# A doubling for a triangular inverse that carries L times the inverse instead of the inverse itself

## What was changed

XR is split into Xr and Rt. The doubling carries Rt alone: `x_mm` multiplies P with Rt only (128 columns a matrix for 256, one PSUM bank a group for two), ScalarE copies one bank a group and level, and VectorE copies none. The first product, of the 2 x 2 blocks, has Rt alone too, so GpSimd no longer fills X with the identity. After the last level VectorE makes X as identity plus the product, in one add of 128 x 512 a group (`inverse`). The last level's product had 128 columns before, and has them after.

```diff
-            def xr_evac(it, lev, g):
-
-                for b in range(2 - g):
-                    act.wait_ge(sem("x_mm"), (it * (NLEV + 1) + lev) * 4 + 2 * g + b + 1)
-                    act.activation(XR[:, 4 * g + 2 * b:4 * g + 2 * b + 2, :, :].rearrange("p a b c -> p (a b c)"), ps[:, 2 * g + b, :], ACT.Copy).then_inc(sem("xr"), 1)
+            def rt_evac(it, lev, g):
+
+                act.wait_ge(sem("x_mm"), (it * (NLEV + 1) + lev) * 2 + g + 1)
+                act.activation(Rt[:, G4[g], :].rearrange("p a b -> p (a b)"), ps[:, 2 * g, :], ACT.Copy).then_inc(sem("rt"), 1)
...
                 for lev in range(NLEV):
-                    for g in range(2):
-                        xr_evac(it, lev + 1, g)
+                    for g in range(2 if lev < NLEV - 1 else 0):
+                        rt_evac(it, lev + 1, g)
...
-            def xr_evac(it, lev, g):
-
-                dve.wait_ge(sem("x_mm"), (it * (NLEV + 1) + lev) * 4 + 2 * g + 2)
-                dve.tensor_copy(XR[:, 4 * g + 2:4 * g + 4, :, :].rearrange("p a b c -> p (a b c)"), ps[:, 2 * g + 1, :]).then_inc(sem("xr_b"), 1)
+            def inverse(it, g):
+
+                dve.wait_ge(sem("x_mm"), (it * (NLEV + 1) + NLEV) * 2 + g + 1)
+                dve.tensor_tensor(Xr[:, G4[g], :], quad(2 * g), bc(ident, 4), ALU.add).then_inc(sem("xr"), 1)
...
-                xr_evac(it, 0, 1)
                 for lev in range(NLEV):
                     if lev < NLEV - 1:
                         joint(lev + 1, 0)
+                    else:
+                        inverse(it, 0)
                     chain_s(pi, lev)
                     if lev < NLEV - 1:
                         joint(lev + 1, 1)
-                    xr_evac(it, lev + 1, 1)
+                    else:
+                        inverse(it, 1)
...
-                    pool.tensor_copy(Xr[:, G4[g], :], bc(ident, 4)).then_inc(sem("xi"), 1)
...
-                def x_mm(g, lhsT, parts=2):
+                def x_mm(g, lhsT, start=False):
                     for n, q in enumerate(range(4 * g, 4 * g + 4)):
-                        last = mm(pairs(g)[:, n, 0:parts, :].rearrange("p w c -> p (w c)"), lhsT[:, q, :], XR[:, q, 0:parts, :].rearrange("p w c -> p (w c)"), start=False)
-                        if n % 2:
-                            last.then_inc(sem("x_mm"), 1)
+                        last = mm(ps[:, 2 * g, n * P:(n + 1) * P], lhsT[:, q, :], Rt[:, q, :], start=(start and n == 0))
+                    last.then_inc(sem("x_mm"), 1)
...
-                    pe.wait_ge(sem("xr"), (it * (NLEV + 1) + lev) * 3 + 2 + g)
-                    need(pe, "xr_b", it * (NLEV + 1) + lev + g)
+                    pe.wait_ge(sem("rt"), (it * NLEV + lev) * 2 + g + 1)
                     if lev < NLEV - 1:
                         r_mm(g, Pm[lev])
-                        x_mm(g, Pm[lev])
-                    else:
-                        x_mm(g, Pm[lev], parts=1)
+                    x_mm(g, Pm[lev])
```

More of the change, by code:

```diff
@@ L178, in build @@
         pend = [at(f"pend{i}", 67.875 + 0.03125 * i, [P, NCH]) for i in range(3)]
-        Lm, Km0, Tr0, XR, Er, Xf = row(72, 0, 100, ("Lm", [P, NQ, P]), ("Km0", [P, NQ, P]), ("Tr0", [P, NQ, P], F32R),
-            ("XR", [P, NQ, 2, P], F32R), ("Er", [P, NQ, P], F32R), ("Xf", [P, NQ, P]))
-        Xr, Rt = XR[:, :, 0, :], XR[:, :, 1, :]
+        Lm, Km0, Tr0, Xr, Rt, Er, Xf = row(72, 0, 100, ("Lm", [P, NQ, P]), ("Km0", [P, NQ, P]), ("Tr0", [P, NQ, P], F32R),
+            ("Xr", [P, NQ, P], F32R), ("Rt", [P, NQ, P], F32R), ("Er", [P, NQ, P], F32R), ("Xf", [P, NQ, P]))
         Pm = row(12, 0, 36, *[(f"Pm{lev}", [P, NQ, P], F32R) for lev in range(NLEV)])
@@ L216, in quad @@
             return ps[:, bank, :].rearrange("p (a b) -> p a b", b=P)
-        def pairs(g):
-            return ps[:, 2 * g:2 * g + 2, :].rearrange("p b (n w c) -> p (b n) w c", n=2, w=2)
         def firsts(t, lev):
@@ L489, in inverse_turned @@
                     act.wait_ge(sem("t_mm"), pi * 2 + g + 1)
-                    act.activation(Tr[pi % 2][:, G4[g], :], pairs(g)[:, :, 1, :], ACT.Copy).then_inc(sem("tr"), 1)
+                    act.activation(Tr[pi % 2][:, G4[g], :], quad(2 * g + 1), ACT.Copy).then_inc(sem("tr"), 1)
                 def l_turned(g):
                     act.wait_ge(sem("lt_mm"), it * 2 + g + 1)
-                    act.activation(Rt[:, G4[g], :], pairs(g)[:, :, 1, :], ACT.Copy).then_inc(sem("lt"), 1)
+                    act.activation(Rt[:, G4[g], :], quad(2 * g), ACT.Copy).then_inc(sem("lt"), 1)
                 def w_evac(cp):
@@ L541, in _ @@
                 turned(it, 2)
-                xr_evac(it, 0, 0)
+                rt_evac(it, 0, 0)
                 turned(it, 3)
-                xr_evac(it, 0, 1)
+                rt_evac(it, 0, 1)
                 if it == 0:
@@ L1083, in _ @@
                     pool.tensor_tensor(Tr[par][:, qs, :], Tr[par][:, qs, :].bitcast(F32), bc(ident, 2), ALU.add).then_inc(sem("t0"), 1)
-                for g in range(2):
-                    need(pool, "xf", (it - 1) * 2 + g + 1)
-                    need(pool, "fix_mm", (it - 1) * 2 + g + 1)
-                    pool.tensor_copy(Xr[:, G4[g], :], bc(ident, 4)).then_inc(sem("xi"), 1)
                 if it == 0:
@@ L1335, in miss @@
                 def miss(g):
-                    pe.wait_ge(sem("xr"), (pi * (NLEV + 1) + NLEV) * 3 + 2 + g)
-                    pe.wait_ge(sem("xr_b"), pi * (NLEV + 1) + NLEV + g)
+                    pe.wait_ge(sem("xr"), pi * 2 + g + 1)
                     pe.wait_ge(sem("xs"), pi + 1)
@@ L1343, in miss @@
                     for n, q in enumerate(range(4 * g, 4 * g + 4)):
-                        last = mm(pairs(g)[:, n, 1, :], Xr[:, q, :], ident_r[:, :], start=(n % 2 == 0))
+                        last = mm(ps[:, 2 * g + 1, n * P:(n + 1) * P], Xr[:, q, :], ident_r[:, :], start=(n == 0))
                     last.then_inc(sem("t_mm"), 1)
@@ L1381, in lt_mm @@
                     for n, q in enumerate(range(4 * g, 4 * g + 4)):
-                        last = pe.transpose(pairs(g)[:, n, 1, :], Lm[:, q, :], ident)
+                        last = pe.transpose(ps[:, 2 * g, n * P:(n + 1) * P], Lm[:, q, :], ident)
                     last.then_inc(sem("lt_mm"), 1)
@@ L1415, in first_blocks @@
                         pe.wait_ge(sem("o_ev"), QCH)
[L1416 to L1422, removed]
+                    r_mm(g, Tr[par], start=True)
+                    x_mm(g, Tr[par], start=True)
                 def double(lev, g):
                     pe.wait_ge(sem("pm"), (it * NLEV + lev) * 2 + g + 1)
-                    pe.wait_ge(sem("xr"), (it * (NLEV + 1) + lev) * 3 + 2 + g)
-                    need(pe, "xr_b", it * (NLEV + 1) + lev + g)
+                    pe.wait_ge(sem("rt"), (it * NLEV + lev) * 2 + g + 1)
                     if lev < NLEV - 1:
                         r_mm(g, Pm[lev])
-                        x_mm(g, Pm[lev])
-                    else:
-                        x_mm(g, Pm[lev], parts=1)
+                    x_mm(g, Pm[lev])
                 def rows_of_pair(lev):
```

## The program it belongs to

```
def step(state, inp):
    r_t, w_t, k_t, v_t, a_t, b_t = inp
    sa = einsum('bhvk,bhk->bhv', state, a_t)
    state = state * w_t + sa * b_t + v_t * k_t      # outer products
    return state, einsum('bhvk,bhk->bhv', state, r_t)
```

## Baseline

| | before |
|---|---|
| time, median of 3 runs | 654.51 us (654.12 to 655.05) |
| profiled execution, slowest core's span | 654.1 us |
| spans of the 8 cores | 651.7 to 654.1 us |
| TensorE busy | 610.0 us, 93% |
| VectorE busy | 436.8 us, 67% |
| ScalarE busy | 327.0 us, 50% |
| copies into XR by ScalarE, 128 x 512 (L467) | 144, 78.9 us, 597 ns each |
| copies into XR by VectorE, 128 x 512 (L845) | 48, 32.8 us, 684 ns each |
| stretch of the doublings | 203.8 to 474.3 us |
| TensorE busy in 307 to 342 us (one unit) | 34.65 of 35.00 us, granted clock 1.00 |
| VectorE, ScalarE busy in the same stretch | 24.01, 22.16 us |

### Profiler output for the unedited kernel

How to read it: one execution, slowest core, us unless ns; L and a number is a source line. 1 busy time by engine, 2 the same in 40 slices (tenths; PEclk the granted TensorE clock), 3 DMA queues, 4 the chain that set the end, 5 groups by cost and what they waited for, 6 DMA issues and landing times.

```text
span 654.1 us, 10781 instructions; the slowest of 8 cores (651.7 to 654.1 us)
## 1 busy us (share of the span) xinstructions
PE 610.0 (93%) x4055; PEld 522.0 (80%) x4055; DVE 436.8 (67%) x874; ACT 327.0 (50%) x603; POOL 195.4 (30%) x155
## 2 busy tenths in 40 slices
PE   0699999999878999999999999999998899999997
PEld 0598888889747788877878788887887799999995
DVE  2897777744688767866687667674652437777775
ACT  4565111113748676685748667664631453333331
POOL 0300213110237252534335133533000054334441
PEclk9869999999967999999999999999999988888887
DMA  8995698954100010000100010000205399999300
GB/s 238 345 337 160 193 292 300 275 182 156 51 0 1 10 66 1 2 9 1 66 2 1 1 65 2 2 1 2 98 1 193 122 315 341 334 346 348 126 1 32
DMA packets 16546, 82.02 MB, mean 125 GB/s; under 512 B 1648, under 2 KB 2416, under 8 KB 13680
## 3 DMA queue, kind: packets, MB, share of 16 engines
q1 hardware_dynamic: 16496, 81.34, 37.8%
HBM read 80.81 MB, written 0.52 MB: 124 GB/s over the span
## 4 chain that ended last, share of the span: by engine, by line
PE 86%; DVE 5%; ACT 3%; DMA 3%; issue 1%; SPq 1%; DVEq 0%; ACTq 0%
PE ps L1110 82%; DMA adas<-adaw 3%; PE ps L1192 2%; PE ps L1382 1%; DVE sh L838 1%; SPq L254 0%; ACT L557 0%; PE ps L1253 0%; DVE sm L800 0%; SPq L260 0%; DVE sm L806 0%; DVE sb_s L793 0%; ACT XR L467 0%; DVE pe__109 L817 0%; SPq L272 0%
## 5 line engine op out<-in xcount | busy, mean ns | idle before, releaser
L1110 PEld LDWEIGHTS ps<-h,slot 128*128 128x128 f32 x704 | 96.1, 218 | 3.5 <-issue 1.7
L1110 PE MATMUL ps<-h,slot 128*128 128x130 f32 x704 | 96.5, 304 | 1.5 <-DVE h L992 1.5
L1104 POOL TENSOR_TENSOR dlo<-slot,dhi 128x1024 fp32r<-128x1024 f32 x22 | 52.0, 2364 | 133.4 <-ACT dhi L597 133.4
L467 ACT ACTIVATE XR<-ps 128x512 fp32r<-128x512 f32 x144 | 78.9, 597 | 11.2 <-PE ps L1110 9.3
L644 DVE SCALAR_TENSOR_TENSOR junk<-adat,cond 128x1024 f32<-128x1024 f32 x40 | 60.9, 1522 | 18.0 <-DMA adat<-adaw 16.2
L876 DVE TENSOR_TENSOR Pm<-ps,con 128x256 fp32r<-128x256 f32 x80 | 33.6, 422 | 39.1 <-PE ps L1110 38.2
L838 DVE SCALAR_TENSOR_TENSOR sh<-sh,pend,ps 64x64 f32<-64x64 f32 x128 | 35.6, 278 | 35.1 <-PE ps L1110 32.9
L1083 POOL TENSOR_TENSOR Tr<-Tr,con 128x256 fp32r<-128x256 f32 x32 | 23.2, 726 | 114.7 <-DVE Tr L888 114.7
L1110 PE MATMUL ps<-XR,Pm 128*128 128x256 f32 (+1 forms) x320 | 55.7, 297 | 0.0
L1036 POOL TENSOR_TENSOR wlo<-wraw,whi 128x1024 fp32r<-128x1024 f32 x9 | 23.8, 2651 | 99.9 <-ACT whi L344 99.9
L602 ACT ACTIVATE gu<-ps,vec 128x128 f32<-128x128 f32 x44 | 17.8, 454 | 57.8 <-PE ps L1110 57.8
(11 more groups left out here) (237 smaller groups left out, 1350.8 us busy)
## 6 DMA issues: line engine op xcount, KB each, us to landing
slot<-wffn SPq DMA_DIRECT2D x22, 1536.0 KB, 20.6
adat<-adaw SPq DMA_DIRECT2D x40, 512.0 KB, 7.6
wring<-wown SPq DMA_DIRECT2D x5, 1024.0 KB, 6.7
wraw<-wpre SPq DMA_DIRECT2D x9, 512.0 KB, 6.4
X<-xF SPq DMA_DIRECT2D x4, 1024.0 KB, 12.5
adas<-adaw SPq DMA_DIRECT2D x8, 512.0 KB, 14.9
wo<-wout SPq DMA_DIRECT2D x4, 1024.0 KB, 5.9
con<-consts SPq DMA_DIRECT2D x1, 736.0 KB, 10.9
```

The costliest lines, as they stand in the source:

```text
L467: act.activation(XR[:, 4 * g + 2 * b:4 * g + 2 * b + 2, :, :].rearrange("p a b c -> p (a b c)"), ps[:, 2 * g + b, :], ACT.Copy).then_inc(s ...
L1104: pool.tensor_tensor(dlo[:, f % 4, :], slots[f % RING][:, 2 * D:], dhi[:, f % 4, :].bitcast(F32), ALU.subtract).then_inc(sem("dlo"), 1)
L1110: return pe.matmul(dst, lhsT, rhs, start=start, stop=stop, skip_group_check=True)
```

## Forecast, written ahead of the run

TensorE was taken as the limit in the changed stage, its sequence almost without gaps. The terms summed as 654.5 - 4.0 + 1.6 - 0.5 = 651.6 us, with a range of 648.4 to 655.2 us in 8 cases of 10.

## Measured

New time over old: 1.0495, so slower.

The changed kernel takes 688.6 us (median of 5, 681.96 to 694.27) against 654.62 us (654.12 to 655.51) for the kernel before: ratio 1.0495, 95% interval 1.0428 to 1.0563. It is 5% slower. Its profiled execution took 681.96 us, the slowest core's span is 680.2 us. Some executions of any kernel here run slower with cores of one die at a lower clock, so ratios are taken over those whose dies agree (for the changed kernel the ones of 682.99 and 691.57 us), and the profiled one, whose dies lie 10 us apart, is read because those two show the same low clocks (0.882 to 0.948 a core).

A forecast was written before the change was run, and what follows sets the result against it.

The forecast's parts named there:

- Half the columns: Doubling: five of six products a unit go from 256 to 128 columns, saving 0.05 us each 80 times, 4.0 us.
- The late add of the identity: Last level of odd units: VectorE's new add delays state update and TensorE by 0.4 us, four units, 1.6 us.
- A small gain where ScalarE is late: Where ScalarE is late, another small gain was held in hand, given no size and left out of the sum.
- The first unit: Without a state chain to fill waits, one copy for two before the next level may bring back 0.5 us.
- The copies on ScalarE and VectorE: In the doubling, copies mostly run beside TensorE, so dropping some (ScalarE two for three, VectorE none for one) saves little.
- A small matmul is paid by its issue, not by its columns: Doubling's products: halving the columns of four matmuls saves only about 0.05 us in 0.62.
- The stages behind: Stages after the doubling start as much earlier and do not take the gain back; no separate term.
- The way to the other side that was named: Narrow product saves nothing, delayed state chain costs 0.4 us in seven units: about 657 us; slower overall was given 0.13.

## Afterwards

### Why the prediction was wrong

The main cause of the slowdown is TensorE's clock. The narrow product makes it fall to half, 1.2 GHz, for 57 to 92 us a core in the stretch of the doublings, against 3 to 7 us before. (The doublings run in eight units of 35 to 39 us, numbered from 0; a unit has five levels, and a level two groups of four products.) With the 256-column product put back alone (its second half a copy that nobody reads) the kernel took 657.6 us beside 655.9 us for the kernel before, and the clock was held; with the copies put back alone it took 701.1 us and was not.

- Half the columns were to save 0.05 us a group of four matmuls, 4.0 us in all. Right at full clock: a full level with two groups went from 2.86 to 2.75 us. Against the run with the wide product alone put back, a unit at full clock is 0.4 to 0.5 us shorter, which makes about 3.5 us over eight units.
- The late add of the identity was to cost 0.4 us in the last level of the four odd units, and nothing in the even ones. Right in the main: that level takes 2.54 us for 2.22 in an odd unit, and 2.62 for 2.62 in units 2 and 4; but unit 6 pays as the odd ones do, 2.54 for 2.21, so five units pay 0.33 us. Missing from the sum was a second cost, in units 2 and 4: in level 2 TensorE waits 0.50 us for ScalarE's copy `vu`, 0.31 before, as the copy ahead of it now starts after four matmuls and not after two. With the wide product put back that made 0.23 us a unit. A small gain where ScalarE is late had been kept in hand; it was a small loss.
- The first unit was to gain 0.5 us, with one copy in place of two. Too large: with few copies and the wide product that unit took 35.2 us for 35.4, on cores with as long a fall of the clock in it.
- The copies on ScalarE and VectorE were said to save little. Right: 41 us of work left those two engines, and with the copies put back beside the narrow product an odd unit at full clock took 0.07 us more, and units 2 and 4 the same.
- Together, at full clock: the units are 0.14 to 0.18 us shorter than before, the last but one 0.05. An estimate from the run with the wide product put back (657.6 us, less the 3.5 us above, against 655.9) is 1.8 us saved where 2.9 were forecast. That is a matter of size; the sign was lost by the next step.
- "A small matmul is paid by its issue, not by its columns", and from that a sum with every term at full clock, as in the rows that it was read from. This step failed. The columns that cost nearly nothing in time also kept the clock up, and the sum had no term for it. Unit 0 takes 48.7 to 52.0 us in the changed kernel, for 34.5 to 35.8, because the clock falls 5 to 7 us into it as before, but comes back 37 to 45 us later, shortly before the unit's end, and not after 3 to 7. An odd unit in which the clock falls takes 44.2 to 45.8 us for 35.6. With the wide product put back in the first product and the first two levels of the odd units alone, those falls were gone and the kernel took 671.0 and 672.3 us; the 15 us or so that remained are unit 0's.
- The stages behind were to take nothing back. They changed too, in the kernel's favour: the convolution that follows ran at clock 1.00 on all eight cores where it had been held at 0.81, 105.8 us for 122.7. Without that the kernel would be some 17 us slower still (an estimate from these two numbers).
- The way to the other side that was named, a state chain delayed in seven units at 657 us, was a scheduling loss of a few us. The real one was not among the rivals.

The Trainium skill ("TensorE: Matmul & The Clock Gate", Part 1) says that the slow clock is the default and that activity releases it. The run with the wide product put back agrees (5 us a core at half clock for 77), the runs with fillers, told below, do not show it. The same part (HAM oscillation) tells of falls by idle gaps between bursts. No gap is seen here: in 258 to 277 us of a core that fell, TensorE was busy 19.00 of 19.00 us, and ahead of the fall it waited for nobody. Here the measurement decides: a TensorE without gaps can fall too.

Where it falls is a matter of neighbours. In odd units the fall came 6 to 9 us in, within 2 us of the end of twelve matmuls of 64 columns that take 1.81 us. With eight of them left out and the product narrow everywhere, no core fell in an odd unit, and the kernel took 666.7 us. The number of columns alone is not what counts. Two 512-column fillers a level (matmuls of their own, whose result nobody reads), which stream exactly as many columns as were taken out but in time of their own, left 61 us a core at half clock on average and took 719 us (698 to 752); the same columns inside the wide product cost 0.05 to 0.08 us a group and left 5 us. Why the one holds the clock and the other does not is not settled by these runs.

Left open: why the same odd unit falls on one core and not on another of the same execution, and what gives the convolution its full clock. In the changed kernel the cores reached that stage 21 us apart (543.0 to 564.4 us, each from its own start), and none of the eight lost anything by the clock there. In the kernel before they came within 2.2 us, and with the wide product only in the odd units within 3.5 us, and then all of them had 0.81. The Trainium skill ("TensorE: Matmul & The Clock Gate", Part 1, on the peak-current limiter) states that a die is held at 13/16 once three of its cores run dense matmuls; 0.81 is that number. The changed kernel does not fit that sentence: by their spans all eight cores were in the convolution together for some 80 us (564 to 649), and all had 1.00. With the copies put back two cores of a die had 1.00 and the other two 0.82. The measurement decides. That cores out of step escape the limit is only a guess, since in that run the cores were as far apart (544.2 to 566.0 us) and six of the eight were held.

### What to carry to other kernels

Columns that a matmul carries at nearly no cost may be what keeps TensorE's clock up: here they cost 0.05 to 0.08 us a group and held a clock worth 31 us (657.6 for 688.6). In such a stage of short matmuls a product can be kept wide with columns that nobody needs, inside the same matmuls; matmuls added beside them cost their own time and did not hold the clock. Where cores drift apart after a change (21.5 us here, 2.4 before), compare span and clock core by core first: here the clock explained it. And the busy share of TensorE, 93% in both kernels, shows nothing of a half clock.

### What was not expected of the hardware

- TensorE fell to half clock with no idle time: 30.00 of 30.00 us busy at 0.50 in 215 to 245 us. Once down in unit 0, the narrow kernel stayed down some 40 us.
- Four matmuls of 256 columns (fp32r) hold up the next work by 0.53 us, four of 128 columns by 0.45 (358.38 to 358.91 us on core 4 before, 298.26 to 298.71 on core 1 after): half the columns, 85% of the time.
- One core of the run with two fillers a level never fell after 197 us and finished in 649.0 us, in spite of some 18 us of added matmuls, the shortest of all profiled cores; its neighbours in that execution took 681 to 718 us. Its first unit took 33.5 us and its convolution 105.8 us.
- Each run whose cores lost the clock unevenly in the doublings (56.9 to 91.9 us in the changed kernel) had cores with full clock in the convolution, and the runs that lost it evenly had none. Whether the one causes the other is not shown.
